# Output blocks 2 and 3 built in the read half of prg, and the second gate product moved, in a hybrid short-convolution and RG-LRU block

### What is the reference?

```python
mod = silu(c) @ w_ada + b_ada                   # (B, 3D)
shift, scale, gate = split(mod, 3)
h = rmsnorm(x, g_norm) * (1 + scale) + shift
z = h @ w_in                                    # D = 1024 -> 4*1024 + 2*1280 + 2*1024 columns
sc_b, sc_c, sc_v, sc_g, rg_v, rg_g, m_a, m_b = split(z)
u   = causal_dwconv(sc_c * sc_v, width 3)
y_a = (sc_b * u * silu(sc_g)) @ sc_w_out        # mixer A
v   = causal_dwconv(rg_v, width 4)
y_b = (rg_lru(v) * silu(rg_g)) @ rg_w_out       # mixer B, a linear recurrence over time
merged = sigmoid(m_a + b0) * y_a + sigmoid(m_b + b1) * y_b
out = rmsnorm(x + gate * (merged @ w_out), g_final)
```

### What was edited?

In tiles 0 to 6 the output blocks 2 and 3 are built and stored from prg: two float32 rows of 512 cover four bfloat16 rows, so block 2 takes rows 2 to 5 and block 3 rows 6 to 9 of the half that the tile's Y items have read. Before, tile 0 alone did so, and tiles 1 to 6 used vbuf. Tile 7 keeps sgb. In the list H2 the second gate product V1 stands behind Y7, the last merge piece of tile 0, and no longer ahead of P3 and Y7.

```diff
-H2 = ("... P0 P1 Y6 g8 V0 Z7 P2 g9 V1 P3 Y7 "
+H2 = ("... P0 P1 Y6 g8 V0 Z7 P2 g9 P3 Y7 V1 "
       "L0 a6 O0 T0 L1 b6 O1 T1 L2 a7 O2 T2 L3 O3 T3 b7")
@@ it_O
         if i == NT - 1 and s >= 2:
             t1 = sgb[:, 2 * k:2 * k + 2, :].rearrange("p k t -> p (k t)")
             t1B = sgbB[2 * k:2 * k + 2]
-        elif i == 0 and s >= 2:
+        elif s >= 2:
             p0 = 2 + 4 * (s - 2)
-            t1 = prg[:, 0, p0:p0 + 4, :].rearrange("p k t -> p (k t)").bitcast(F32)
-            t1B, t1X = prgB[0][p0:p0 + 4:2], prgB[0][p0 + 1:p0 + 4:2]
+            t1 = prg[:, i % 2, p0:p0 + 4, :].rearrange("p k t -> p (k t)").bitcast(F32)
+            t1B, t1X = prgB[i % 2][p0:p0 + 4:2], prgB[i % 2][p0 + 1:p0 + 4:2]
         else:
             t1 = vbuf[:, 2 * k:2 * k + 2, :].rearrange("p k t -> p (k t)")
             t1B = vbufB[2 * k:2 * k + 2]
-        if i or s < 2:
+        if s < 2 or i == NT - 1:
             t1X = []
```

More of the change, by code:

```diff
@@ L281 @@
       "A5 B5 R7 G5 a5 b5 R8 G6 A6 B6 R9 G7 A7 B7 G8 G9")
-H2 = ("r0 r1 Z0 r2 Z1 Y0 g0 r3 Y1 g1 r4 Z2 g2 Y2 r5 Z3 g3 r6 Y3 g4 Z4 r7 g5 Y4 r8 Z5 g6 Y5 r9 Z6 g7 P0 P1 Y6 g8 V0 Z7 P2 g9 V1 P3 Y7 "
+H2 = ("r0 r1 Z0 r2 Z1 Y0 g0 r3 Y1 g1 r4 Z2 g2 Y2 r5 Z3 g3 r6 Y3 g4 Z4 r7 g5 Y4 r8 Z5 g6 Y5 r9 Z6 g7 P0 P1 Y6 g8 V0 Z7 P2 g9 P3 Y7 V1 "
       "L0 a6 O0 T0 L1 b6 O1 T1 L2 a7 O2 T2 L3 O3 T3 b7")
```

### What does the profiler show before the change?

One profiled execution on the slowest core, in us unless ns is written; L12 is line 12 of the kernel. 1 busy time (PEld: TensorE's weight loads), 2 busy tenths in 40 slices (PEclk: granted clock), 3 DMA queues, 4 the chain that ended last, 5 costly groups with the idle time before them and its releaser, 6 DMA issues.

```text
span 1468.7 us, 22570 instructions; the slowest of 8 cores (1454.7 to 1468.7 us)
## 1 busy us (share of the span) xinstructions
PE 1400.0 (95%) x6624; PEld 637.7 (43%) x6624; DVE 1032.6 (70%) x1539; ACT 873.9 (60%) x1313; POOL 309.4 (21%) x552
## 2 busy tenths in 40 slices
PE   0799999989999899999999999999999999999996
PEld 0444444434444344444444444444444444444443
DVE  3366997867687667887587876878678876877514
ACT  3337887855785347873588536874388735873211
POOL 3111232322222112221123102221022201221013
PEclk9899999999999999999999999999999999999998
DMA  9999769989999953566435753385535664335511
GB/s 199 184 186 187 200 162 173 151 218 251 233 201 240 278 195 119 180 208 219 153 121 187 215 188 138 122 247 186 174 124 184 202 219 149 128 137 175 201 70 72
DMA packets 64712, 263.44 MB, mean 179 GB/s; under 512 B 21712, under 2 KB 21840, under 8 KB 45264
## 3 DMA queue, kind: packets, MB, share of 16 engines
q1 hardware_dynamic: 52608, 215.59, 44.1%
q0 software_dynamic: 11408, 44.30, 19.9%
q10 hardware_dynamic: 576, 2.10, 0.5%
HBM read 262.76 MB, written 39.32 MB: 206 GB/s over the span
## 4 chain that ended last, share of the span: by engine, by line
PE 85%; DMA 12%; issue 1%; ACT 1%; DVE 1%; SPq 0%; POOL 0%; another core or an unknown queue 0%; DVEq 0%; ACTq 0%; POOLq 0%
PE bank L617 57%; PE bank L811 8%; PE bank L803 7%; PE bank L852 6%; DMA ring_s<-wm 5%; PE bank L742 4%; DMA sgb_s<-x 2%; DMA ring_s<-wall 2%; DMA xb_s<-x 1%; DMA out<-vbuf_s 1%; DMA wsc<-ring_s 1%; PE bank L634 1%; PE bank L1011 1%; PE bank L885 0%; PE pst L590 0%
## 5 line engine op out<-in xcount | busy, mean ns | idle before, releaser
L617 PE MATMUL bank<-hT_s,ring_s 128*128 128x512 bf16 x4096 | 902.7, 379 | 2.5 <-DMA ring_s<-wm 2.2
L617 PEld LDWEIGHTS bank<-hT_s,ring_s 128*128 128x128 bf16 x4096 | 400.2, 98 | 486.2 <-issue 5.4
L708 DVE SCALAR_TENSOR_TENSOR vbuf_s<-rbuf_s,cst_s,vbuf_s 128x512 f32<-128x512 f32 x240 | 179.3, 748 | 71.6 <-POOL rbuf_s L705 59.9
L822 POOL TENSOR_TENSOR merged_s<-ubuf_s,gbuf_s 128x512 bf16<-128x512 f32 x64 | 98.1, 1533 | 252.8 <-DVE gbuf_s L820 252.6
L811 PE MATMUL bank<-prg_s,ring_s 128*128 128x512 bf16 x640 | 148.6, 379 | 0.0
L653 ACT ACTIVATE pbuf_s<-bank 128x512 f32<-128x512 f32 x64 | 38.1, 596 | 159.1 <-PE bank L617 157.7
L852 PE MATMUL bank<-wout_s,merged_s 128*128 128x512 bf16 x484 | 111.2, 383 | 5.9 <-DVE vbuf_s L858 5.5
L774 DVE TENSOR_TENSOR_SCAN trb_s<-ab_s,hst_s,tib_s 128x512 f32<-128x512 f32 x80 | 106.5, 1339 | 0.6
L803 PE MATMUL bank<-pa_s,ring_s 128*128 128x512 bf16 x448 | 105.8, 379 | 0.0
L704 ACT ACTIVATE vbuf_s<-bank,cst_s 128x512 f32<-128x512 f32 x80 | 61.9, 774 | 62.1 <-PE bank L617 61.5
L811 PEld LDWEIGHTS bank<-prg_s,ring_s 128*128 128x128 bf16 x640 | 62.6, 98 | 75.5
(11 more groups left out here) (138 smaller groups left out, 1747.8 us busy)
## 6 DMA issues: line engine op xcount, KB each, us to landing
ring_s<-wsc SPq DMA_DIRECT2D x82, 1024.0 KB, 5.5
ring_s<-wsc SPq DMA_DIRECT2D x48, 1088.0 KB, 5.1
xb_s<-x SPq DMA_DIRECT2D x59, 512.0 KB, 5.9
ring_s<-wm POOLq DMA_DIRECT2D x16, 1088.0 KB, 15.4
out<-vbuf_s SPq DMA_DIRECT2D x28, 512.0 KB, 5.9
ring_s<-wall POOLq DMA_DIRECT2D x11, 1024.0 KB, 45.8
wsc<-ring_s SPq DMA_DIRECT2D x9, 1024.0 KB, 11.7
wsc<-ring_s SPq DMA_DIRECT2D x8, 1088.0 KB, 12.0
```

The lines of the kernel that those rows point to most:

```text
L617: ins = e.matmul(bk[:, :], lhsT=w[:, o:o + 128], rhs=hT[h][:, kc, :], start=(kc == 0), stop=(kc == 7))
L708: dve((lambda e, t=t, w=w: e.scalar_tensor_tensor(out=v_, in0=rb_[:, t:t + TT], scalar=w, in1=v_, op0=ALU.mult, op1=ALU.add)), [rbB_, vB_, ...
L822: pool(lambda e: e.tensor_tensor(out=merged[:, j, :], in0=ga_[:], in1=gb_[:], op=ALU.add), [gaB_, gbB_], [mergedB[j]] + ([lentB[1]] if i = ...
```

### How long did it take before?

| what | value |
| --- | --- |
| time, median of 3 runs | 1468.01 us (lowest 1464.67) |
| profiled execution: span of the slowest core (5) | 1468.7 us |
| spans of the 8 cores | 1454.7 to 1468.7 us |
| PE busy | 1400.0 us (95%) |
| DVE busy | 1032.6 us (70%) |
| ACT busy | 873.9 us (60%) |
| POOL busy | 309.4 us (21%) |
| DMA queues q1 and q0, share of 16 engines | 44.1% and 19.9% |
| idle time of PE before L1011 (gate product), core 5 | 4.7 us |
| idle time of PE before L852 (output product), core 5 | 5.9 us |

### What was expected?

TensorE was taken to set the pace from tile 2 on, leaving gains only before that: 6.8 + 7.2 us, 14 us at most, less 6 us for late data, giving 1460 us, range 1452 to 1467.

### Faster or slower?

New time over old: 0.9969, so close to no change.

The kernel now takes 1462.69 us (median; 1468.01 before): 0.9969 of the time before, 95% interval 0.9959 to 0.9978. So 0.3 to 0.6% faster, some 5 to 8 us. In some runs the cores of a die show a lower granted clock and take longer; the ratios are those of the other runs, and so differ a little from the quotient of the medians. The profiled execution took 1458.96 us.

A forecast was written before the change was run, and what follows sets the result against it.

The forecast's parts named there:

- 14 us of waits taken away: Tile 0's second gate product and tile 1's output: waits and slow matmuls removed, 6.8 and 7.2 us, 14 us at most.
- TensorE sets the pace from tile 2 on: Later tiles: TensorE's work follows on itself without a gap, so moving their output blocks removes no TensorE wait.
- The gate product waits for its load, whatever engine the view names: Second gate product: its 4.75 us wait is for its weight piece's load, though the view names a ScalarE instruction.
- The lower clock: Second gate product's 16 matmuls after the wait: 6.36 us against 3.62 for the first gate product, 2.7 us lost.
- the first term, 6.8 us: Second gate product behind the last merge piece: about 4.1 us of wait and 2.7 us of lower clock go.
- 0.7 us of wait: Second gate product after the move: the part of its wait that the merge piece's 18 matmuls do not fill.
- The second term, 7.2 us: Tile 1's output block 3: about 5.5 us of bank wait, traced to block 0's store, and 1.7 us of slow matmuls go.
- The discount of 6 us for late weights and rows of x: DMA engines 97% busy from 344 to 515 us: earlier TensorE meets data not yet there, 6 us taken off the gain.

### Why was the prediction right, and where its terms were off?

The prediction was 1460 us, within 1452 to 1467: 14 us of waits taken away, less 6 us given back. Measured were 1462.69 us.

**Main cause.** Both parts of the change take a wait of TensorE away. One is the wait of the second gate product for its own weight piece: with that product alone put behind the last merge piece, the kernel took 0.9968 of the time before (0.9956 to 0.9979). The other is the wait of tile 1's output block 2 for the store of block 0: with the blocks alone in prg it took 0.9981 (0.9968 to 0.9994). The intervals overlap; in the mean way of the cores from the first gate product to the work behind tile 1's output the first took off 7.1 us and the second 4.9. Together they gave 0.9969 in one measurement and 0.9944 in another.

**TensorE sets the pace from tile 2 on: right.** The prediction let no gain come from the later tiles. From the work behind tile 1's output to the end each core takes 928.7 us on average before and after. So the blocks of tiles 2 to 6 in prg bring nothing; of that part only tile 1 counts.

**The gate product waits for its load, whatever engine the view names: right.** The view had named a ScalarE instruction on the slowest core and the DMA on most others. When the product read the first gate piece again and its own piece was not loaded, the wait of 3.7 to 6.2 us was gone on all cores, with the same banks and the same ScalarE work. In the kernel before the piece landed at 307.9 us on core 5, and the product started at 308.12. The lower clock was rightly counted too. Busy time by stretch in the kernel before, core 5 (the last three figures of a row are TensorE's granted clock, the DMA share and GB/s), during the first gate product and at the start of the second:

```profile
295.40:299.00 3.60, 3.60 (x18) 1.67 (x17) 1.43 (x3) 3.56 (x6) 1.27 (x1) 1.00 0.98 198
...
308.00:311.20 3.20, 3.08 (x8) 1.16 (x9) 0.00 (x0) 2.75 (x4) 0.00 (x0) 0.50 0.53 225
```

Behind 4.75 us of idleness the granted clock is 0.50, the 1.2 GHz level, and 16 matmuls took 6.36 us; at 1.00 the same number took 3.62. The Trainium skill, "TensorE: Matmul & The Clock Gate", Part 1, gives these two levels, the lower for an array that has been idle; the trace agrees.

**The size of the first term, 6.8 us: nearly.** The prediction took 4.1 us off the wait and 2.7 us of lower clock behind it. From the first gate product to the first output product the cores took 25.6 us before and 19.5 us after on average (20.8 when measured again), so 6.1 and 4.8 us less. The prediction left 0.7 us of wait; on the slowest core after 2.46 us stay, and the 16 matmuls behind took 5.30 us.

**The second term, 7.2 us: right mechanism, too large.** This was the wait for the store of block 0 and the slow matmuls behind it. It was read from the slowest core, where the wait for the store was 5.49 us; on the other cores it was 0 to 4.9 us. With the blocks alone in prg that wait was gone on every core, and the stretch from the first output of tile 0 to the work behind tile 1's output fell by 5.2 us on average, from 215.0 to 209.8.

**The discount of 6 us for late weights and rows of x: twice too large, and late data are only a part of it.** From the first gate product to the work behind tile 1's output the cores needed 240.6 us on average; the two parts alone took 7.1 and 4.9 us off that, together 9.4 (8.5 when measured again): about 3 us are missing.

Some of it is gain that the two parts share, which the sum of 14 us counts twice. In one profiled execution of each kernel, with the gate product alone moved, TensorE's wait for the store of block 0 fell from 23.2 to 10.7 us, summed over the cores (1.6 us a core), though the blocks were in vbuf as before; with the gate's second piece not loaded it fell to 13.5. Why an earlier TensorE waits less for that store stays open.

The rest came with late data. Behind the first output product of tile 0 and up to the work behind tile 1's output, TensorE waited for weights and for banks that are freed late 4.0 us, summed over the cores, with the blocks alone in prg, and 17.4 us (12.6 when measured again) with the gate product moved as well: 1.1 to 1.7 us a core more. The longest of these waits, in the kernel after on its slowest core, step by step:

```profile
435.60 1.99 SPq L521 DMA_DIRECT2D xb_s<-x  x2
...
455.30 1.06 ACT L528 ACTIVATE sgb_s<-xb_s 128x1024 bf16<-128x1024 f32 x1 [8.24 <-DMA xb_s<-x]
...
456.56 0.15 DVE L529 TENSOR_SCALAR stat_s<-stat_s 128x1 f32<-128x1 f32 x1 [7.66 <-ACT sgb_s L528]
...
461.82 0.69 DVE L671 SCALAR_TENSOR_TENSOR gbuf_s<-gbuf_s,bank 128x512 f32<-128x512 f32 x1 [0.66 <-ACT gbuf_s L670]
462.65 1.89 PE L852 MATMUL bank<-wout_s,merged_s 128*128 128x512 bf16 x8 [3.17 <-DVE gbuf_s L671]
```

ScalarE stands 8.24 us for rows of x of tile 3, its next work and VectorE's come late, a bank is freed late, and TensorE waits 3.17 us for the output product of tile 1. This wait is not new. In the kernel before it stood on four cores, 8.7 us in sum (7.0 after), and on core 2 it was longer than any after:

```profile
463.54 1.06 ACT L528 ACTIVATE sgb_s<-xb_s 128x1024 bf16<-128x1024 f32 x1 [10.05 <-DMA xb_s<-x]
...
470.88 3.43 PE L852 MATMUL bank<-wout_s,merged_s 128*128 128x512 bf16 x8 [4.98 <-DVE gbuf_s L671]
```

With the blocks alone in prg it shrank to 2.7 us, on one core; with the gate product moved as well it is back. The waits for merge weights near 395 us grew in the kernel after, from 2.5 to 10.3 us in sum, but came to 2.2 when measured again. With the four loads of x for tile 3 left out of the whole change, both waits were gone on all cores, and the stretch from the first output of tile 0 on took 209.3 us in place of 211.7 and 211.3. So late data hold this stretch up by 2.0 to 2.4 us; whether it is these rows that queue behind the weights, their place in the SyncE queue, or the 2 MB that they add to full DMA engines was not separated.

**The total, 1460 us: 2.7 us low.** Two terms off by a few microseconds each in opposite ways, the second wait and the discount, nearly cancelled: that the total came so close is partly luck. One step was missing: the metric is the slowest of eight cores, and that is the core that still waits. In the profiles, the way from the first gate product to the work behind tile 1's output took 240.6 us on average and 244.5 on the slowest core before; after, 231.3 and 235.8 (232.1 and 236.9 when measured again). The gain is the step from slowest to slowest, 8.7 and 7.6 us in these profiles, and single runs scatter by as much as it amounts to. Why the timed difference was 5 us in one measurement and 8 in the other stays open.

### What carries over to other kernels?

Where an in-order engine waits for one late load, put work that is ready in front of the waiting operation; count the wait and the slow matmuls behind it, but only as far as the next loads are there, since a product moved ahead may just wait for its own weights (3.83 us here). Two waits that lie one behind the other are not simply added: taking the first away left less of the second (10.7 us in place of 23.2, over eight cores). Read such a wait on all cores and not on the slowest alone, for its size differs from 0 to 5.5 us between them and the slowest core is another one afterwards. A scratch buffer that a store holds can be swapped for one whose readers are through, and it pays only in the tile where TensorE did wait.

### What did the runs show of the hardware?

Not loading one piece of a shared stream, or moving the product that waits for it, let a smaller wait turn up at the neighbours: at merge weights ahead of it (0.9 to 2.0 us), at the next product's weights behind it (3.83 us). From 284 to 310 us, in the kernel after, the two issuing queues share the DMA engines nearly evenly, and the gate piece took 22.2 us to land. DMA queues of that stretch (packets, MB, share of 16 engines) and the issue:

```profile
q0 software_dynamic: 619, 2.40, 56.5%
q1 hardware_dynamic: 759, 4.01, 43.9%
...
ring_s<-wada POOLq DMA_DIRECT2D x1, 1024.0 KB, 22.2
```

The Trainium skill, "DMA: Bandwidth & Descriptors", section "Issuing engines are not separate DMA queues", says that transfers issued by different engines run on the same 16 DMA engines and interleave; these two shares, which fill them, agree.

A wait of about the same length did not always cost clock: behind 2.46 us of waiting the 16 matmuls took 5.30 us on core 7 of the kernel after, but on core 4, when the same kernel was measured again, behind 2.44 us, they took 3.61 us.
